# Stick-breaking attention: the softplus head made by ScalarE, and head and tail added inside VectorE's running sum

**Profile.** One profiled execution on the slowest core, in us unless ns is written; L12 is line 12 of the kernel. 1 busy time (PEld: TensorE's weight loads), 2 busy tenths in 40 slices (PEclk: granted clock), 3 DMA queues, 4 the chain that ended last, 5 costly groups with the idle time before them and its releaser, 6 DMA issues.

```text
span 1856.7 us, 22996 instructions
## 1 busy us (share of the span) xinstructions
PE 1619.0 (87%) x8880; PEld 1362.7 (73%) x8880; DVE 1096.8 (59%) x1826; ACT 729.6 (39%) x1003; POOL 786.8 (42%) x291
## 2 busy tenths in 40 slices
PE   5799987899899988999649998879999988999992
PEld 5688775668777768888548877656877776888881
DVE  5426557665756655777451454776475565487774
ACT  1333234433323242667333323443332224257660
POOL 2344444155474534444234434315436454434441
PEclk9999988899999999999869999879999999899996
DMA  8245344236554228899442232222332322779994
GB/s 284 69 136 163 101 143 152 82 105 180 175 155 159 68 84 290 302 382 381 169 162 91 85 112 79 91 71 68 125 120 85 108 71 83 283 275 381 382 356 160
DMA packets 249209, 314.22 MB, mean 169 GB/s; under 512 B 8448, under 2 KB 196480, under 8 KB 249088
## 3 DMA queue, kind: packets, MB, share of 16 engines
q1 hardware_dynamic: 231568, 255.38, 41.7%
q10 hardware_dynamic: 12368, 38.35, 5.3%
q0 software_dynamic: 5152, 18.88, 2.8%
HBM read 268.54 MB, written 44.04 MB: 168 GB/s over the span
## 4 chain that ended last, share of the span: by engine, by line
PE 53%; DVE 24%; DMA 7%; POOL 6%; ACT 6%; issue 4%; ACTq 1%; DVEq 0%; SPq 0%; POOLq 0%
PE pj L454 13%; PE pj L455 13%; PE pj L456 13%; PE ov L625 4%; DVE hT_lo L1690 4%; POOL w_lo L1855 3%; ACT hT_hi L926 3%; DMA raw<-in_w_in 2%; PE tr L617 2%; DVE ada_part L1308 2%; DVE val L1761 2%; POOL merged L1883 2%; DVE hT_lo L1714 2%; DVE aux L1499 2%; PE sc L609 1%
## 5 line engine op out<-in xcount | busy, mean ns | idle before, releaser
L454 PE MATMUL pj<-w_hi,hT_hi 128*128 128x256 f32 (+3 forms) x1744 | 620.6, 356 | 21.7 <-POOL w_lo L1855 15.5
L1855 POOL TENSOR_TENSOR w_lo<-raw,w_hi 128x2048 fp32r<-128x2048 f32 (+2 forms) x85 | 390.8, 4598 | 551.2 <-ACT w_hi L926 551.1
L455 PE MATMUL pj<-w_lo,hT_hi 128*128 128x256 f32 (+3 forms) x1744 | 599.8, 344 | 0.0
L456 PE MATMUL pj<-w_hi,hT_lo 128*128 128x256 f32 (+3 forms) x1744 | 599.6, 344 | 0.0
L454 PEld LDWEIGHTS pj<-w_hi,hT_hi 128*128 128x128 f32 x1744 | 339.4, 195 | 78.9 <-POOL w_lo L1855 22.0
L456 PEld LDWEIGHTS pj<-w_hi,hT_lo 128*128 128x128 f32 x1744 | 337.4, 193 | 37.3
L455 PEld LDWEIGHTS pj<-w_lo,hT_hi 128*128 128x128 f32 x1744 | 338.4, 194 | 32.5 <-issue 0.5
L926 ACT ACTIVATE w_hi<-raw 128x2048 fp32r<-128x2048 f32 (+2 forms) x94 | 178.3, 1896 | 194.5 <-PE pj L456 136.3
L1849 POOL TENSOR_TENSOR raw<-raw,cond 128x1024 f32<-128x1024 f32 x80 | 152.7, 1915 | 158.3 <-DMA raw<-in_w_ada 158.3
L1308 DVE TENSOR_REDUCE ada_part<-raw 128x128 f32<-128x1024 f32 x80 | 158.5, 1981 | 1.3 <-POOL raw L1849 1.3
L1067 ACT ACTIVATE logit<-logit,mneg 128x128 f32<-128x128 f32 (+1 forms) x96 | 54.0, 563 | 215.6 <-DVE mneg L1492 215.6
(11 more groups left out here) (321 smaller groups left out, 2608.8 us busy)
## 6 DMA issues: line engine op xcount, KB each, us to landing
raw<-in_w_in SPq DMA_DIRECT2D x48, 1024.0 KB, 6.2
raw<-in_w_ada SPq DMA_DIRECT2D x80, 512.0 KB, 4.0
y_rows<-val ACTq DMA_DIRECT2D x34, 512.0 KB, 6.9
x_rows<-mask SPq DMA_DIRECT2D x23, 512.0 KB, 8.0
raw<-in_e_up SPq DMA_DIRECT2D x11, 1024.0 KB, 14.4
gate<-in_e_up SPq DMA_DIRECT2D x11, 1024.0 KB, 13.9
gate<-in_e_gate SPq DMA_DIRECT2D x10, 1024.0 KB, 13.1
merged<-in_e_down SPq DMA_DIRECT2D x10, 1024.0 KB, 12.4
```

The lines of the kernel that those rows point to most:

```text
L454: nc.tensor.matmul(dst, sta[0], mov[0], start=first, stop=False)
L455: nc.tensor.matmul(dst, sta[0], mov[1], start=False, stop=False)
L456: return nc.tensor.matmul(dst, sta[1], mov[0], start=False, stop=final)
L1855: nc.gpsimd.tensor_tensor(wlo(p), raws(p), whi(p).bitcast(F32), ALU.subtract).then_inc(*ev("w_low_by_pool", p))
```

**Timings so far.**

| what | value |
|---|---|
| median of 3 runs | 1863.85 us (1860.87 to 1864.05) |
| profiled execution | 1858.6 us, span 1856.7 us |
| TensorE busy | 1619.0 us, 87% |
| VectorE busy | 1096.8 us, 59% |
| ScalarE busy | 729.6 us, 39% |
| GpSimd busy | 786.8 us, 42% |
| 251 to 345 us (stick-breaking, layer 0) | TensorE 73.48, VectorE 72.81, ScalarE 37.35, GpSimd 31.66 us busy of 94.00; clock 0.84 |
| 1140 to 1250 us (the same, layer 1) | TensorE 87.10, VectorE 85.72, ScalarE 49.99, GpSimd 30.75 us busy of 110.00; clock 0.84 |

**Computes.**

```python
def stick_weights(s, t_idx, s_idx, q0, end):
    z = s * HEAD_DIM ** -0.5
    strict = s_idx < t_idx
    log_keep = jnp.where(strict, jax.nn.log_sigmoid(-z), 0.0)
    after = lax.cumsum(log_keep, axis=3, reverse=True) - log_keep
    return jnp.where(strict, jnp.exp(jax.nn.log_sigmoid(z) + after), 0.0)
```

**Patch.** ScalarE makes the head too, with Relu into a buffer of its own, between its Exp and its Ln. VectorE's instruction that added head and tail goes, and the scan, whose second operation was a bypass, reads tail and head as its two inputs and adds both to the running value. Aux holds four rows of 512 columns; rows 2 and 3 take the heads.

```diff
                             step(nc.scalar.activation(a, a, ACT.Exp, scale=-1.0), ("sp", l, i, 1))
+                            nc.scalar.activation(aux[:, 2 + i % 2, 0:w], logit[i % 3][:, 0:w], ACT.Relu).then_inc(
+                                *ev("softplus_head", (l, i)))
                             nc.scalar.activation(a, a, ACT.Ln, bias=1.0).then_inc(*ev("softplus_tail", (l, i)))
...
-                        z, s = logit[j % 3][:, 0:w], aux[:, j % 2, 0:w]
+                        z, s, head = logit[j % 3][:, 0:w], aux[:, j % 2, 0:w], aux[:, 2 + j % 2, 0:w]
+                        dve.wait_ge(*af("softplus_head", (l, j)))
                         dve.wait_ge(*af("softplus_tail", (l, j)))
-                        step(nc.vector.scalar_tensor_tensor(out=s, in0=z, scalar=0.0, in1=s, op0=ALU.max, op1=ALU.add),
-                             ("softplus", l, j))
-
-                        step(nc.vector.tensor_tensor_scan(s[:, ::-1], s[:, ::-1], s[:, ::-1], 0.0, ALU.add, ALU.bypass),
+                        step(nc.vector.tensor_tensor_scan(s[:, ::-1], s[:, ::-1], head[:, ::-1], 0.0, ALU.add, ALU.add),
                              ("sums", l, j))
                         nc.vector.tensor_tensor(z, z, s, ALU.subtract).then_inc(*ev("log_weights", (l, j)))
```

**Effect.** New time over old: 0.9925, so faster.

| | median us | range |
|---|---|---|
| before (5 runs) | 1863.85 | 1859.87 to 1864.05 |
| after (5 runs) | 1848.29 | 1841.98 to 1850.64 |

The ratio is 0.9925, 95% interval 0.991 to 0.9941: 0.75% faster, by the ratio 1863.85 x 0.0075 = 14.0 us (11.0 to 16.8). The traces therefore say where about 10.5 us went.

The account below looks back on a forecast made before the run. The prediction took VectorE to set the pace in the stick-breaking stages: 7.8 us from removed sums plus 2 us of escaped waits minus 2.8 us for the Relus gives 7 us, so 1863.85 - 7 = 1857 us, range 1849 to 1865.

Parts of the forecast that it names:

- VectorE sets the pace there: Stick-breaking stages, 251 to 345 and about 1140 to 1250 us: VectorE bounds them; TensorE waits 16.8 us for its probT copy.
- Only about half the units pay, 7.8 of 15 us: Removed sums: the chain runs through about eight per layer, near 3.9 us each layer, 7.8 us in both.
- The wait for GpSimd moves to the next instruction, and 2 us of it are escaped: Scan behind w_lo: it meets the sum's wait, but the shorter chain may escape one product at perhaps two places, 2 us.
- ScalarE's fourth activation takes back 2.8 us: ScalarE's 32 Relus fit its idle time, but the weights' Exp waits behind four activations; TensorE's shortest steps spare 0.35 us: 2.8 us back.
- The scan is no longer with a second addition: VectorE's scan: length taken as unchanged, since it already read two streams and cost 1.22 us at 512 columns.
- The slower ending, transposes delayed by the fourth activation: Weights' Exp and TensorE's transposes 0.47 us later in most of 32 units: about 1870 us; chance of slower 0.09.

**Why the prediction was right in its direction and half the size.**

The main cause of the measured gain: in the two stick-breaking stages VectorE sets the pace, and the change took 12.98 us out of its busy time (165.76 to 152.78 us, from the end of the first unit's subtraction to the end of the last one's in each stage), of which 11.65 us came out as time (206.00 to 194.35 us). Over eight kernels with different work for VectorE or ScalarE there, the kernels before and after among them, the stages were VectorE's busy time plus 39 to 42 us. The forecast was 7 us, to 1857 us; the measured median, 1848.29 us, lies 0.7 us below the lower end of the forecast's range (1849), and the time by the ratio, 1849.9 us, just inside.

- **VectorE sets the pace there: right.** With VectorE's sum made twice per unit the kernel took about 15 us more (ratio 1.008), and with the separate sum put back beside ScalarE's Relu it took 1861.72 us, against 1861.55 us before the change.
- **Only about half the units pay, 7.8 of 15 us: wrong, and the first of two steps that failed.** The forecast counted the sums that the chain of waits showed, at their undisturbed lengths. Before and after, all 32 sums, scans and subtractions take 86.2 and 68.9 us of VectorE, 17.3 less. Against that, other VectorE instructions in the stages took over 3 us longer. The small scalings of the latent norms (128 x 4) are most of it: in each layer GpSimd's product w_lo, the low half of a weight, caught one, and these took 2.0 and 4.0 us before and 4.5 us each after. VectorE's busy time fell by 13.0 us and the stages by 11.65 us. With every sum made twice, 15.3 us more of undisturbed work, the stages took 15.98 us longer. Nor is there another fixed share: with the change in the 24 units of 128, 384 and 512 columns alone, 11.9 us of undisturbed sums, the stages gained 5.32 us. What came out each time was the change of VectorE's busy time with its waits, to within about 1.5 us, whether or not the chain of waits ran through the removed sums.
- **The wait for GpSimd moves to the next instruction, and 2 us of it are escaped: near.** With undisturbed lengths taken off (0.27 to 1.22 us, by width and instruction), the three instructions waited about 29 us before and 27 us after, some 2 us less. That the size fits is partly luck: the latent norms' scalings waited 3.1 us longer, so with it VectorE's waits for GpSimd did not fall. The Trainium skill (SBUF — State Buffer, section "Who interferes with whom") says that a VectorE instruction with two SBUF inputs contends with a GpSimd instruction that reads SBUF, and that on trn2 a tensor_reduce never does. The trace agrees on both: beside GpSimd's w_lo, scans of 256 columns took up to 4.93 us instead of 0.69 and sums up to 4.56 us instead of 0.43, while a reduction put in the sum's place stayed at 0.40 to 0.43 us in all eight units of 256 columns.
- **ScalarE's fourth activation takes back 2.8 us: wrong, the second step that failed.** Nothing that can be seen was taken back. Without the Relus, and the sum gone all the same, the stages took 194.75 us, with them 194.35. ScalarE still waited 34.3 us for logits in 94 us of the first stage (36.5 before). The 0.35 us that TensorE waited for VectorE's copy in its shortest step was not the room that the weights' Exp had.
- **The scan is no longer with a second addition: right.** It took 1.22 us at 512 columns with the bypass and 1.21 us with the addition.
- **The slower ending, transposes delayed by the fourth activation, did not come.** With ScalarE's Relu made and the separate sum kept on VectorE, the kernel is within 0.2% of the one before (ratio 0.9996, 0.9981 to 1.0011).

Put together, in the two stages: where the forecast had 7.8 + 2 - 2.8 = 7 us, sums, scans and subtractions took about 16.7 us less, waits included, other VectorE instructions about 3.5 us more, VectorE's idle time grew by 1.3 us, and ScalarE took nothing back; that leaves the 11.65 us, but for 0.2 us of records that overlap. The ratio of the runs gives 14.0 us (11.0 to 16.8), so it does not clash with the stages' 11.65; but the one pair of traces shows no further gain outside them, and whether there is one stays open.

How the gain divides between units is only partly settled. With the change in the 24 units of 128, 384 and 512 columns alone the gain was 4.7 us, in the 8 units of 256 columns alone 5.2 us, though the first hold 11.9 us of undisturbed sums and the second 3.4 us. Where the sums of the 256-column units were kept, they took 23.6 us in all, against 22.8 before, and longer waits of other instructions used up more: 2.7 us in the scans of 384 and 512 columns, 2.7 us in the latent norms' scalings. Where GpSimd's product and VectorE meet depends on when each arrives, and every shift deals these waits anew.

**What to carry to other kernels.**

Find the engine whose idle time stays the same from variant to variant: on that engine count every instruction, on the chain of waits or off it, with the waits that stretch its records. An instruction moved from it to an engine with long idle stretches may cost nothing there: here ScalarE's waits for logits were 36.5 us in 94 before and still 34.3 us after. Where GpSimd's long products run beside it, a VectorE instruction with two inputs in SBUF can take ten times its own length (0.43 us became 4.56), and eight such sums cost the stages 6.3 us. Eight reductions of 0.41 us, with one input, cost 0.8 us in the same places. One input alone is no protection, though, as the next section shows.

**What the runs showed of the hardware that was not expected.**

A VectorE tensor_scalar of only 4 columns with one input in SBUF waited for GpSimd's product to its end, 4.55 us, where a reduction over 256 columns, put in the sum's place in another kernel, did not wait at all. The timeline of the change shows it (start, length, instruction):

```profile
283.45 4.57 POOL L1855 TENSOR_TENSOR w_lo<-raw,w_hi 128x2048 fp32r<-128x2048 f32 x1 [4.09 <-ACT w_hi L926]
283.50 4.55 DVE L1390 TENSOR_SCALAR st<-st 128x4 f32<-128x4 f32 x1
```

The Trainium skill (SBUF — State Buffer, section "Who interferes with whom") lists tensor_scalar among the operations that can enter a two-port mode, under conditions on their operands, and so contend. This record agrees, and shows that few columns do not protect it; that it ran in that mode no run shows.
